# A wait for two table stores, moved to the writes of their buffers

## The diff under test

The two waits leave their place between the loop over the output tiles and the half tiles, and stand in the second norm directly ahead of its first write to `tg`. Nothing else differs.

```diff
-        def second_norm(f_half, post, gains, dst_hi, dst_lo, shift=None):
+        def second_norm(f_half, post, gains, dst_hi, dst_lo, shift=None, stored=()):
 
             f_half(0, 0)
             f_half(1, 0)
...
             rstd_on_all()
+            for s in stored:
+                dve.wait_ge(s, 32)
             norm_half(0, gains, dst_hi, dst_lo, shift)
...
                     tiles(f"ffn{layer}_out_b", add_out, (out_chunk, 1), splits="last", then=more_turns5 if layer else constants5, last=2)
-            if layer:
-                for k in (2, 3):
-                    dve.wait_ge(sem(f"tab_stored{k}"), 32)
-
             def add_half(t, h):
...
             if layer:
-                second_norm(add_half, post, lambda c: gain[:, c:c + 1], h_hi, h_lo, lambda c: mod[:, c:c + 1])
+                second_norm(add_half, post, lambda c: gain[:, c:c + 1], h_hi, h_lo, lambda c: mod[:, c:c + 1], (sem("tab_stored2"), sem("tab_stored3")))
```

## The program it belongs to

```python
for layer in range(DEPTH):
    ...                                     # pool mixer, then attention
    f = conv_glu_ffn(rms_norm(x, ffn_pre_g[layer]), ...)
    x = x + rms_norm(f, ffn_post_g[layer])  # ends with  (gelu(gate) * val) @ w_out
...
h = _modulate(_rmsnorm(x, norm_mix_g[i]), sh1, sc1)
y = _s5_mixer(h, ...)                       # scans with complex powers of lam_bar
```

## Baseline

| what | value |
|---|---|
| time, median of 3 runs | 2463.3 us (2462.04 to 2466.59) |
| profiled execution: its own time | 2464.36 us |
| profiled execution: its span | 2462.6 us |
| TensorE busy | 2334.7 us, 95% of the span |
| VectorE busy | 1498.7 us, 61% |
| ScalarE busy | 1097.0 us, 45% |
| chain that ended last, share of TensorE | 79% |
| the same chain, share of VectorE | 13% |
| the same chain, piece "DMA tab_dram<-tv" | from 1055.48 us, 6.02 us long |

### Profiler output for the unedited kernel

The page is one execution under the profiler, slowest core; times in us unless marked ns, Lnnn a source line. Parts: engine busy times, 40 slices in busy tenths (PEclk is TensorE's granted clock), DMA queues, the critical chain, the costliest instruction groups (busy, mean ns, idle before and its releaser), DMA issues.

```text
span 2462.6 us, 34942 instructions
## 1 busy us (share of the span) xinstructions
PE 2334.7 (95%) x12834; PEld 1963.7 (80%) x12834; DVE 1498.7 (61%) x2173; ACT 1097.0 (45%) x1768; POOL 456.4 (19%) x448
## 2 busy tenths in 40 slices
PE   9999999888889999979798999999999999999998
PEld 8788888766778788767588888888877778988887
DVE  5785788857578868868835423436757752642433
ACT  5653553445555444643244313325457862431331
POOL 0120122322422212235510000010014431000001
PEclk9999999899999999989899999999999999999999
DMA  5355543212335455444122222222221112222222
GB/s 204 137 181 186 187 172 110 81 62 81 104 107 200 163 170 198 164 150 162 71 86 83 88 102 99 89 94 88 89 86 37 57 54 99 103 86 102 102 85 69
DMA packets 56349, 282.52 MB, mean 115 GB/s; under 512 B 7996, under 2 KB 19008, under 8 KB 28336
## 3 DMA queue, kind: packets, MB, share of 16 engines
q1 hardware_dynamic: 34144, 213.85, 24.2%
q0 software_dynamic: 12560, 58.80, 6.8%
q10 hardware_dynamic: 9536, 8.39, 1.0%
HBM read 265.15 MB, written 15.86 MB: 114 GB/s over the span
## 4 chain that ended last, share of the span: by engine, by line
PE 79%; DVE 13%; ACT 3%; issue 2%; POOL 1%; DMA 1%; SPq 0%; ACTq 0%; DVEq 0%; POOLq 0%
PE ps L481 23%; PE ps L483 22%; PE ps L482 22%; DVE w_lo L1876 3%; PE ps L1031 1%; PE ps L1033 1%; PE ps L1032 1%; PE ps L1071 1%; DVE tg L1941 1%; DVE v L2518 1%; ACT w_hi L1145 1%; POOL sqsum L2818 1%; PE ps L810 1%; PE ps L1087 1%; DVE x L1967 1%
## 5 line engine op out<-in xcount | busy, mean ns | idle before, releaser
L481 PE MATMUL ps<-h_hi,w_hi 128*128 128x512 f32 (+1 forms) x2016 | 741.5, 368 | 27.0 <-DVE w_lo L1876 12.5
L1876 DVE TENSOR_TENSOR w_lo<-raw,w_hi 128x1024 fp32r<-128x1024 f32 x386 | 510.0, 1362 | 405.0 <-ACT w_hi L1145 404.7
L482 PE MATMUL ps<-h_lo,w_hi 128*128 128x512 f32 (+1 forms) x2016 | 731.3, 363 | 0.0
L483 PE MATMUL ps<-h_hi,w_lo 128*128 128x512 f32 (+1 forms) x2016 | 731.2, 363 | 0.0
L1145 ACT ACTIVATE w_hi<-raw 128x1024 fp32r<-128x1024 f32 x386 | 386.8, 1052 | 417.9 <-PE ps L483 416.2
L481 PEld LDWEIGHTS ps<-h_hi,w_hi 128*128 128x128 f32 x2016 | 387.0, 192 | 93.4 <-issue 15.5
L481 PE MATMUL ps<-a_hi,w_hi 128*128 128x512 f32 (+1 forms) x1164 | 424.5, 365 | 14.0 <-DVE f L2366 3.7
L482 PEld LDWEIGHTS ps<-h_lo,w_hi 128*128 128x128 f32 x2016 | 387.0, 192 | 57.6 <-issue 1.0
L483 PEld LDWEIGHTS ps<-h_hi,w_lo 128*128 128x128 f32 x2016 | 386.8, 192 | 57.2
L482 PE MATMUL ps<-a_lo,w_hi 128*128 128x512 f32 (+1 forms) x1164 | 421.9, 362 | 0.0
L483 PE MATMUL ps<-a_hi,w_lo 128*128 128x512 f32 (+1 forms) x1164 | 421.7, 362 | 0.0
(11 more groups left out here) (395 smaller groups left out, 2706.2 us busy)
## 6 DMA issues: line engine op xcount, KB each, us to landing
raw<-weights_dram SPq DMA_DIRECT2D x161, 1024.0 KB, 4.8
ada_w<-ada_dram POOLq DMA_DIRECT2D x48, 1024.0 KB, 5.1
raw<-weights_dram SPq DMA_DIRECT2D x32, 704.0 KB, 3.9
par<-par_dram SPq DMA_DIRECT2D x8, 1152.0 KB, 8.0
par_dram<-plane POOLq DMA_DIRECT2D x10, 512.0 KB, 3.8
tab<-tab_dram SPq DMA_DIRECT2D x8, 512.0 KB, 6.2
x_tok<-x_rows_dram SPq DMA_DIRECT2D x4, 512.0 KB, 5.6
x<-x_in_dram SPq DMA_DIRECT2D x1, 2048.0 KB, 14.6
```

Source lines behind the costliest of these rows:

```text
L481: nc.tensor.matmul(dst, w_hi[:, o:o + P], rhs_hi, start=start, stop=False)
L482: nc.tensor.matmul(dst, w_hi[:, o:o + P], rhs_lo, start=False, stop=False)
L483: return nc.tensor.matmul(dst, w_lo[:, o:o + P], rhs_hi, start=False, stop=last)
L1876: nc.vector.tensor_tensor(w_lo[:, o], raw[:, o], w_hi[:, o].bitcast(f32), SUB).then_inc(w_split, 1)
```

## A guess before measuring

The prediction took the chain of waits from TensorE through one table store and back through VectorE as the bound. Gains of 3.5 + 1.8 = 5.3 us off 2463.3 us gave 2458.0 us, range 2455.8 to 2460.2.

## Measured

The edit hardly moved the run time (-0.3%).

The changed kernel took 2456.73 us (median of 7 runs, 2454.83 to 2457.97) against 2464.55 us before (7 runs, 2460.99 to 2466.81): a ratio of 0.997, 95% interval 0.996 to 0.998. Repeated on another occasion it took 2457.7 us (11 runs) against 2463.63 us (30 runs), ratio 0.9981, 95% interval 0.9971 to 0.9990. So it is faster, by 2.5 to 7.1 us in the longer comparison. The profiled execution of the changed kernel has a span of 2455.7 us and a time of 2457.46 us.

The account below looks back on a forecast made before the run.

Parts of the forecast that it names:

- The second half tile taken 3.5 us earlier: End of the second feed-forward layer: VectorE takes the second half tile at about 1058.6 instead of about 1062.1, 3.5 us.
- The way from there to the first product 1.8 us shorter: Second layer, second half tile's add to first norm product: 5.93 us as in the first layer, not 7.7; 1.8 us.
- The moved wait free: Ahead of the norm's first buffer write: the wait costs nothing, the store landing near 1061.5, the write coming near 1080.9.
- All of it reaching the end: Behind the norm: everything, next weights and tables included, hangs on this chain, so the 5.3 us reach the end.
- The way to end slower: 14 us behind the norm: clock stays at 1.2 GHz, 11.35 us of matmuls double, 2469.4 us; slower by more: chance 0.03.

## Afterwards

### Why the prediction was right, and where its steps were off

The forecast was 2458.0 us (2455.8 to 2460.2), a gain of 5.3 us. The changed kernel took 2456.73 us, 7.8 us less than the kernel before beside it, and on another occasion 2457.7 us, 5.9 us less. That the first time lies so near the forecast is in part luck: the gain was 2.5 us larger than forecast, and the kernel before took 1.3 us more than the 2463.3 us that the forecast started from. Whether the gain is above 0.2% (4.9 us), to which the forecast gave a chance of 0.56, is not settled: the intervals are 0.2 to 0.4% and 0.1 to 0.29%.

The main cause: VectorE waited, ahead of the two half tiles that TensorE hands over, for the store of the last table, which takes about 6 us to land, although its buffer is not needed there. With the wait moved, the time from that store's issue to the first norm product (L1963) fell from 14.31 to 8.98 us. With the waits put back between the two half tiles it was 13.16 us and the kernel took 2463.32 us, 0.3 us below the kernel before and within the noise (interval -1.2 to 3.2 us); with only the wait for the last store moved it was 8.99 us and 2456.59 us.

- The second half tile taken 3.5 us earlier: right. It was taken about 6.55 us after the issue of the store (the second of two adds in one row that starts 6.21 us after it, with an estimated 0.34 us between their starts) and is now taken 3.06 us after it, when TensorE has finished it: 3.49 us.
- The way from there to the first product 1.8 us shorter, as in the first layer: right. It went from 14.31 - 6.55 = 7.76 us to 8.98 - 3.06 = 5.92 us, against 5.93 us in the first layer. The whole 1.8 us lies ahead of a sum that TensorE makes for the norm (L590): it started about 4.16 us after the second half tile was taken before the change, and 2.32 us after it now. In TensorE's program the sum stands behind 21 matmuls of the second halves. In the kernel before these began only at 1062.17, after the pause of 3.66 us, and took 4.02 us up to the sum: they started 0.21 us apart from 1062.55 to 1065.32, and 0.12 us apart later. All of them 0.12 us apart would have taken an estimated 2.5 us, so about 1.5 of the 1.8 us is the slow restart, by this estimate, and the rest is the late start of the 21. The Trainium skill, "TensorE: Matmul & The Clock Gate", Part 1, says that the engine's clock has two levels, 1.2 GHz after it was idle and 2.4 GHz once it has been busy; the trace agrees, with its 0.21 and 0.12 us and a granted clock of 0.84 in the stretch, 1.00 after the change.
- The moved wait free: right. The store landed 5.9 us after its issue, 19.4 us before the first write to `tg`, and no idle time stands there. The moment given for that write, 1080.9 us, was off (1077.07), since the step took the first part of the program to run alike in every execution, and this one was 3.8 us ahead of it. In a second trace of the changed kernel, which was not ahead, the write came at 1080.99.
- All of it reaching the end: borne out, but not to a tenth. The gain was 7.8 us between the medians of 7 runs and 5.9 us between those of 11 and 30; the interval of the latter, 2.5 to 7.1 us, holds 5.3. What stands above 5.3 us in the first comparison is not shown to have a cause in the change: two traces of the unchanged kernel lie 2.4 us apart, and two of the changed one 3.9 us, ahead of the place where the programs begin to differ. That drift goes with the granted clock: of the two traces of the changed kernel, the one 3.9 us ahead had been at the lower level for 55 us by 1050 us, the other for 61 us. Of the two traces of the unchanged kernel, the one that came 2.4 us later had been there for 72 us, the other for 61 us. The same part of the Trainium skill says that the number of slow matmuls of one kernel changes from run to run; the traces agree, with 55 to 72 us at the lower level in the same part of the program.
- The way to end slower, the clock staying at 1.2 GHz in the 14 us of matmuls behind the norm: did not happen. The granted clock there was 1.00 (0.97 before). In the other two traces with the last store's wait moved it was 0.92 and 0.93, and the matmuls there took 11.95 and 11.92 us instead of 11.35 us, not twice as long.

### What to carry to other kernels

A wait that protects a buffer belongs directly ahead of the first write to that buffer; put ahead of other work on an in-order engine, it holds back all of that work. Here a 6 us store, issued only just before, delayed two adds that touch none of its bytes and through them another engine. Before moving such a wait, look at what the held-back work releases: the gain was 5.3 us, not the 6.07 us that VectorE had been idle, since the second half tile was not finished until 3 us after the store's issue, and part of the gain lay in another engine's pause. For an effect near the scatter of the runs, compare the time from one fixed event to another across several traces; whole times moved by more than the effect between executions of one program, and the time that TensorE spent at its lower clock level is the first thing to compare when they do.

### What the runs showed that was not expected

- With the waits between the half tiles, TensorE paused only 2.38 us, and its matmuls started 0.12 us apart for more than a microsecond after the pause; only then, at 1069.28, did they fall to 0.21 us apart, until about 1072.5. In the kernel before, with a pause of 3.66 us, they were 0.21 us apart from the restart on. If that drop belongs to the pause, it came when the engine was busy again; no run tests what else could have caused it.
- The same 512 KB store landed 2.9 us after its issue from `tg` and 5.9 us after it from `tv` in one trace, that of the changed kernel. Their places beside the weight loads differ. The store from `tg` was issued at 1044.74, 0.58 us ahead of a 1024 KB load; the one from `tv` at 1051.72, 1.15 us behind such a load, and its first packet ran only at 1055.02, when the load's packets had been running since 1051.53. In the kernel before it was the same: 2.9 us for the store 0.59 us ahead of a load, 6.0 us for the one 1.15 us behind. No run changed that order, so its part in the 6 us is not shown.
